# Gate and up as two passes of an expert layer, with filler matmuls in two waits

## Chip, cores and metric

The kernel runs on one core of one Trainium2 chip. The metric is the device time of one execution in microseconds (us); the time before is the median of three runs. Engines are called PE (TensorE matmul), PEld (its weight load), DVE (VectorE), ACT (ScalarE), POOL (GpSimd) and SP (SyncE, which issues nearly all DMAs).

## What is computed

One decoder block for 256 tokens of width 1024, in float32. A mixer (gated short convolution and attention) is followed by a layer norm, and then by a mixture of 32 experts, each a gated MLP of width 256. Each token goes to the two best experts of its best group. The part that matters here:

```python
def hierarchical_moe(x, w_router_group, w_router_expert, w_gate, w_up, w_down):
    ...
    combine = jnp.sum(jax.nn.one_hot(expert_id, N_EXPERTS, dtype=jnp.float32)
                      * gate[..., None], axis=1)
    h = (jax.nn.silu(jnp.einsum('td,edf->tef', xt, w_gate))
         * jnp.einsum('td,edf->tef', xt, w_up)
         * combine[..., None].astype(x.dtype))
    return jnp.einsum('tef,efd->td', h, w_down).reshape(nb_, s_, d_)
```

The gate and up weights of the 32 experts are 32 MB each (1 MB is 1024 KB here), the down weights another 32 MB. All of them are read once.

## The kernel before

The program is written engine by engine, with semaphores; the order on each engine is the order in the text.

The first half (to about 196 us) is the mixer. While it runs, SP already fetches the expert weights that have room: gate and up of the experts 0 to 3 into `gu0`, of 4 to 7 into `gu1`, and down of 0 to 3 into `dn`. There is one buffer for down weights and there are two for gate and up.

Then comes the routing. PE computes the router logits (L1123) and clears four accumulator banks with bf16 zeros (L1136). DVE finds the best group and the two best experts (L803 to L817) and signals `routed`. PE counts the rank of each token within its expert with five small bf16 matmuls (L1141 to L1145). DVE turns ranks into slots, `pick` (L832), and computes how many rounds each quad of experts needs, `bounds` (L853, signal `rounds_done`).

Experts are worked on in quads (`QE` = 4 experts, 8 quads), each quad in rounds of 32 slots per expert. In this case every quad takes one round, so there are 8 rounds; they are numbered 0 to 7 here, like their quads. In a round PE does this, in order:

- gate and up together: 8 contraction chunks, in each of them 4 experts in the four column strips of the array, moving 512 columns (256 of gate, 256 of up) into bank 6 (L1177); it needs `xg`, the gathered tokens, whose first half ACT writes (L600, `xg_a`) and whose second half DVE writes (L859, `xg_v`)
- two transposes of the slot weights (L1183), four filler matmuls (`stay_warm`, L1012)
- two transposes of `hs`, which needs ACT's sigmoid (L607) and two DVE multiplications (L904, L907)
- three filler matmuls, then the down product into banks 4 and 5 (L1204), called y below, which waits for `dn`
- adding the result into the four accumulator banks (L1211)
- the gather of the next round's tokens (L1154), into banks 4 and 5

A float32 matmul is two instructions in the trace, each with a weight load of its own.

SP's order in the expert layer is gate and up of quad q as soon as the pass of quad q - 2 is done (`gu_ps`), then down of quad q - 1 as soon as y of quad q - 2 is done (`y_ps`):

```python
rounds = through(q - 1)
sp.wait_ge(gu_ps, rounds)
load_gu(h, q, range(QE // 2) if last else range(QE))
sp.wait_ge(y_ps, 2 * rounds)
load_dn(q - 1)
if last:
    load_gu(h, q, range(QE // 2, QE))
```

Each of these DMAs moves 1 MB; a quad is 12 of them. The last quad's down weights come as 8 DMAs of half a megabyte (L339). After round 7 DVE, POOL and ACT normalise the rows, and SP writes them out.

Of the kernel before, what the change touches and what calls it, by code (L numbers as in the profile page):

```python
# [58 lines left out]
HALF = 512  # L59
X1_PARTS = TT  # L60

WARM_X, WARM_UNIT, WARM_NORM = 8, 8, 4
WARM_ROUND = 4, 3


def hybrid_block(nc, x, w_in, conv_w, w_out_conv, w_out_attn, w_o, ln1_g, ln1_b,
# [18 lines left out]
    with ctx:  # L85
# [104 lines left out]
        small_in = sem("small_in")  # L190
        raw_in = [sem(f"raw_in{i}") for i in range(NRAW)]
        ln_in = sem("ln_in")
        gu_in = [sem(f"gu_in{i}") for i in range(2)]
        dn_in = sem("dn_in")
        dn_cols_in = [sem(f"dn_cols_in{i}") for i in range(2)]
        out_done = sem("out_done")
# [60 lines left out]
        xg_v = sem("xg_v")  # L257
        put_ps = sem("put_ps")
        put_done = sem("put_done")
        gu_ps = sem("gu_ps")  # L260
        pickw_done = sem("pickw_done")
        sg_done = sem("sg_done")
        hT_ps = sem("hT_ps")
# [35 lines left out]
        @block.sync  # L299
        def _(sp):  # L300
            def load_pair(slot, kind, idx):

                s = raw_in[slot]
                dst = raw[:, slot, :].rearrange("p (k c) -> p k c", k=KC)
                if kind in START:
                    for k in (0, KC // 2):
                        sp.dma_start(dst[:, k:k + KC // 2, :],
                                     win_v[:, k:k + KC // 2, bass.ds(idx * GRP + START[kind], GRP)]
                                     ).then_inc(s, 16)
                elif kind == "ca":  # L310
                    sp.dma_start(dst[:, 0:CC, :], wc_v[:, :, bass.ds(idx * GRP, GRP)]).then_inc(s, 16)
                    sp.dma_start(dst[:, CC:KC, :], wa_v[:, :, bass.ds(idx * GRP, GRP)]).then_inc(s, 16)
                else:
                    for i in range(2):
                        sp.dma_start(dst[:, :, i * P:(i + 1) * P],
                                     wo_v[:, bass.ds(idx * 2 + i, 1), :].rearrange(
                                         "p a (k c) -> p (a k) c", k=KC)).then_inc(s, 16)

            def load_gu(h, q, experts=range(QE)):

                for e in experts:
                    for c, src in ((0, wg_v), (1, wu_v)):
                        sp.dma_start(gu[h][:, e, c, :, :],
                                     src[:, bass.ds(q * QE + e, 1), :, :]).then_inc(gu_in[h], 16)

            def load_dn_one(q, e):

                sp.dma_start(dn[:, bass.ds(e, 1), :, :],  # L328
                             wd_v[:, bass.ds(q * QE + e, 1), :, :]).then_inc(dn_in, 16)

            def load_dn(q):

                for e in range(QE):
                    load_dn_one(q, e)

            def load_dn_cols(h, q):

                for e in range(QE):
                    sp.dma_start(dn[:, e, :, h * HALF:(h + 1) * HALF],  # L339
                                 wd_v[:, q * QE + e, :, h * HALF:(h + 1) * HALF]  # L340
                                 ).then_inc(dn_cols_in[h], 16)

            for t in range(TT):
                sp.dma_start(x1[:, t, :], x_v[:, t, :]).then_inc(x_in, 16)
            ahead = [(e, c) for e in range(QE) for c in range(2)]
            for n in range(PB):
                if n >= NRAW:
                    sp.wait_ge(lo_done, 2 * (n - NRAW + 1))
                load_pair(n % NRAW, *sequence[n])
                if n == 1:  # L350
                    for dst, src in ((wr[:, :, 0:NG], wrg_v), (wr[:, :, NG:NL], wre_v),
                                     (gcol[:, :], gcol_v), (bcol[:, :], bcol_v),
                                     (convw[:, :, 0], convw_v[:, :, 0]), (convw[:, :, 1], convw_v[:, :, 1]),
                                     (convw[:, :, 2], convw_v[:, :, 2])):
                        sp.dma_start(dst, src, allow_slow_non_contiguous=True).then_inc(small_in, 16)  # L355

                if n >= NRAW and n % 3 != 1 and ahead:
                    e, c = ahead.pop(0)
                    sp.dma_start(gu0[:, e, c, :, :], (wg_v, wu_v)[c][:, e, :, :]).then_inc(gu_in[0], 16)
            assert not ahead  # L360
            with sp.Fori(0, JP - 1) as j:
                for i, (kind, idx) in enumerate((("ca", j), ("ga", j + 1), ("gb", j + 1), ("wo", j))):
                    sp.wait_ge(lo_done, UPJ * j + 2 * (PB + i - NRAW + 1))
                    load_pair((PB + i) % NRAW, kind, idx)
                    if i == 1:

                        sp.wait_ge(pv_ps, CC)
                        sp.wait_ge(zl_done, CC)
                        load_dn_one(0, j)
            for n in range(len(sequence) - 2, len(sequence)):  # L370
                sp.wait_ge(lo_done, 2 * (n - NRAW + 1))
                load_pair(n % NRAW, *sequence[n])
            load_dn_one(0, QE - 1)

            for e, ready, count in ((0, unit_done, UNITS - 6),
                                    (1, lo_done, UNITS),
                                    (2, acc_done, 2 * TT), (3, acc_done, 2 * TT)):
                sp.wait_ge(ready, count)
                load_gu(1, 1, [e])

            sp.wait_ge(rounds_done, 1)

            def through(q):

                return sp.value_load(bounds[0:1, bass.ds(q, 1)], min_val=1, max_val=MAX_ROUNDS)

            def load_quad(h, q, last=False):

                rounds = through(q - 1)
                sp.wait_ge(gu_ps, rounds)  # L390
                load_gu(h, q, range(QE // 2) if last else range(QE))
                sp.wait_ge(y_ps, 2 * rounds)
                load_dn(q - 1)
                if last:
                    load_gu(h, q, range(QE // 2, QE))

            with sp.Fori(1, NQ // 2 - 1) as o:
                for h in range(2):
                    load_quad(h, 2 * o + h)
            load_quad(0, NQ - 2)  # L400
            load_quad(1, NQ - 1, last=True)
            sp.wait_ge(y_ps, 2 * through(NQ - 1))
            for h in range(2):
                load_dn_cols(h, NQ - 1)
            for t in range(TT):
                for h in range(2):
                    cols = slice(h * HALF, (h + 1) * HALF)
                    if (t, h) == (TT - 1, 1):
                        sp.wait_ge(last_done, 1)
                    else:  # L410
                        sp.wait_ge(x1_done, X1_PARTS + 2 * t + h + 1)
                    sp.dma_start(out_v[:, t, cols], result[:, t, cols]).then_inc(out_done, 16)
            sp.wait_ge(out_done, 16 * 2 * TT)
# [71 lines left out]
        def _(act):  # L485
# [117 lines left out]

            def compute(n):

                act.wait_ge(gu_ps, n)
                act.activation(sg[:, :], bank[6][:, 0:DE], ACT.Sigmoid).then_inc(sg_done, 1)  # L607
                act.wait_ge(put_ps, n)
                act.activation(put[:, :], bank[7][:, SEQ:2 * SEQ], ACT.Copy).then_inc(put_done, 1)
# [22 lines left out]
        def _(dve):  # L632
# [265 lines left out]
            def compute(c, coming):  # L898
# [5 lines left out]
                dve.tensor_tensor(hs[:, :], sg[:, :], bank[6][:, 0:DE],  # L904
                                  ALU.mult).then_inc(round_link, 1)
                dve.wait_ge(round_link, 2 * c + 2)
                dve.tensor_tensor(hs[:, :], hs[:, :], bank[6][:, DE:2 * DE],  # L907
                                  ALU.mult).then_inc(bank_free[6], 1)
                dve.wait_ge(y_ps, 2 * c + 2)
                dve.tensor_copy(ys[:, HALF:DM], bank[5][:, :]).then_inc(bank_free[5], 1)  # L910
# [37 lines left out]
        def _(pe):  # L948
# [186 lines left out]
            for b in range(2 * TT):  # L1135
                pe.matmul(bank[b][:, :], zeros_b[:, :],  # L1136
                          zeros_b[:, :].unsqueeze(1).to_broadcast([P, HALF // P, P]),
                          start=True, stop=True, skip_group_check=True)
            pe.wait_ge(routed, 1)
            first, second = chosen[:, 0, :], chosen[:, 1, :]  # L1140
            pe.matmul(bank[5][:, 0:NE], before[:, :], first, start=True, stop=True)  # L1141
# [7 lines left out]
            def gather(c):  # L1149

                pe.wait_ge(pick_done, 2 * c + 2)
                for k in range(KC):
# [4 lines left out]
                    if k % 4 == 3:  # L1157
                        mm.then_inc(xg_ps, 1)

            pe.wait_ge(rank_read, 1)  # L1160
            pe.wait_ge(x1p_done, TT)
            gather(0)
            pe.wait_ge(rounds_done, 1)
            def quad(q, first, half, loads, in_columns):
# [3 lines left out]
                    with pe.Fori(first, end) as c:  # L1168
                        pe.wait_ge(xg_a, c + 1)
                        pe.wait_ge(bank_free[6], c + 1)  # L1170
                        pe.wait_ge(gu_in[half], 2 * QE * 16 * loads)
                        for k in range(KC):
                            if k == KC // 2:
                                pe.wait_ge(xg_v, c + 1)
                            for e in range(QE):
                                g = slice(SLOTS * e, SLOTS * (e + 1))
                                mm = pe.matmul(bank[6][g, :], xg[:, k, g], w[:, e, :, k, :],  # L1177
                                               start=(k == 0), stop=(k == KC - 1))
                        mm.then_inc(gu_ps, 1)
                        pe.wait_ge(bank_free[7], c + 1)  # L1180
                        pe.wait_ge(pickw_done, 2 * c + 2)
                        for t in range(TT):
                            mm = pe.transpose(bank[7][:, SEQ + t * P:SEQ + (t + 1) * P],  # L1183
                                              pickw[:, t, :, :].rearrange("p e s -> p (e s)"), ident[:, :])
                        mm.then_inc(put_ps, 1)
                        stay_warm(WARM_ROUND[0], 5)
                        pe.wait_ge(bank_free[6], c + 2)
                        pe.wait_ge(put_done, c + 1)
                        for j in range(FC):
                            mm = pe.transpose(bank[7][:, j * P:(j + 1) * P], hs[:, j::FC],  # L1190
                                              ident[:, :])
                        mm.then_inc(hT_ps, 1)
                        stay_warm(WARM_ROUND[1], 5)
                        pe.wait_ge(bank_free[7], c + 2)
                        for h in range(2):

# [50 lines left out]
```

## Time and profile before

| what | value |
|---|---|
| runs of the kernel | 436.87, 436.94, 439.67 us; median 436.94 us |
| profiled execution: its own time | 436.95 us |
| profiled execution: span, first to last instruction | 435.2 us |
| mean granted TensorE clock over the span | 0.936 |
| busy share of the span: PE, PEld, DVE, ACT, POOL | 86%, 62%, 37%, 30%, 3% |
| DMA: bytes moved, mean rate over the span | 134.75 MB, 310 GB/s |

The span is 1.75 us shorter than the execution's own time; that rest lies before the first instruction and after the last. Times in the rows below are microseconds from the start of the span. The busy shares are means over two halves that have different limits, so that they say little; the rows below are taken stretch by stretch. SPq is SP's sequencer, that is, a DMA being issued.

### The profile page before, as it was taken

The page shows a single profiled execution, that of the slowest core. Times are in us where ns is not written, and L with a number is a line of the kernel's source. Part 1 is how long each engine was busy: PE and PEld are TensorE (multiplying, and loading weights), DVE is VectorE, ACT ScalarE, POOL GpSimd, SP SyncE. Part 2 cuts the span into 40 slices and gives each one's busy share as a digit, 9 for nine tenths or more (in the row PEclk, how much of TensorE's full clock was granted, in tenths as well). Part 3 has the DMA queues.
Part 4 walks back from the last instruction along what each step waited for, and adds up shares of the span by engine and source line. Part 5 has one row for each costly group of instructions (what it writes and reads, how often), then busy time and mean ns, then how long its engine had stood idle before and what let it go on. Part 6 is the DMA issues. An engine that isn't in the chain of part 4 may idle for free.

```text
span 435.2 us, 6918 instructions
## 1 busy us (share of the span) xinstructions
PE 374.5 (86%) x2737; PEld 271.3 (62%) x2737; DVE 162.6 (37%) x334; ACT 131.7 (30%) x225; POOL 11.8 (3%) x34
## 2 busy tenths in 40 slices
PE   7889899999999999995989559579399397499994
PEld 7789898988999999994545215225235153154543
DVE  3444677775455545546722002002002011021216
ACT  4244455544534444345212102102103031021110
POOL 3000000000000000010010000000000000000004
PEclk9999999999999999997999959869879799599999
DMA  8889884646467675979089999999999999999922
GB/s 287 230 292 363 295 289 168 244 161 211 148 212 261 188 265 178 375 302 379 3 291 424 421 420 418 422 419 421 419 419 418 419 421 419 420 413 420 339 94 96
DMA packets 54505, 134.75 MB, mean 310 GB/s; under 512 B 6608, under 2 KB 39376, under 8 KB 42704
## 3 DMA queue, kind: packets, MB, share of 16 engines
q1 hardware_dynamic: 53904, 132.29, 80.4%
q0 software_dynamic: 576, 2.10, 1.2%
q8 instruction: 19, 0.31, 0.3%
q14 instruction: 6, 0.05, 0.0%
HBM read 133.33 MB, written 1.05 MB: 309 GB/s over the span
## 4 chain that ended last, share of the span: by engine, by line
PE 50%; DMA 29%; DVE 9%; SPq 4%; ACT 3%; issue 2%; POOL 1%; DVEq 0%; POOLq 0%; ACTq 0%
DMA dn<-in_w_down 27%; PE bank L961 21%; PE bank L1204 9%; PE bank L1078 5%; PE bank L1177 3%; PE bank L1154 3%; PE bank L1055 3%; SPq L355 2%; PE bank L1211 2%; DVE wl L645 2%; DMA raw<-in_w_in 2%; SPq L328 1%; ACT wh L495 1%; PE bank L1123 1%; PE bank L969 1%
## 5 line engine op out<-in xcount | busy, mean ns | idle before, releaser
L645 DVE TENSOR_TENSOR wl<-raw,wh 128x1024 fp32r<-128x1024 f32 x56 | 68.3, 1224 | 69.2 <-ACT wh L495 69.0
L961 PE MATMUL bank<-xh,wh 128*128 128x256 f32 x288 | 82.9, 288 | 3.8 <-ACT qT L540 2.6
L961 PE MATMUL bank<-xl,wh 128*128 128x256 f32 x288 | 81.5, 283 | 0.0
L961 PE MATMUL bank<-xh,wl 128*128 128x256 f32 x288 | 81.4, 283 | 0.0
L495 ACT ACTIVATE wh<-raw 128x1024 fp32r<-128x1024 f32 x56 | 58.7, 1056 | 66.8 <-PE bank L961 32.5
L1204 PE MATMUL bank<-dn,hT 128*32 128x512 f32 x256 | 40.5, 790 | 38.4 <-DMA dn<-in_w_down 38.4
L961 PEld LDWEIGHTS bank<-xh,wh 128*128 128x128 f32 x288 | 55.2, 192 | 6.5 <-issue 4.8
L1177 PE MATMUL bank<-gu,xg 128*32 128x512 f32 x512 | 56.6, 594 | 0.0
L961 PEld LDWEIGHTS bank<-xl,wh 128*128 128x128 f32 x288 | 55.2, 192 | 0.2 <-issue 0.2
L961 PEld LDWEIGHTS bank<-xh,wl 128*128 128x128 f32 x288 | 55.2, 192 | 0.0
L1204 PEld LDWEIGHTS bank<-dn,hT 128*32 128x32 f32 x256 | 10.2, 139 | 62.5 <-issue 62.1
L910 DVE COPY ys<-bank 128x512 f32<-128x512 f32 x8 | 5.5, 691 | 89.1 <-PE bank L1204 89.1
L1154 PEld LDWEIGHTS bank<-pick,x1p 128*128 128x128 f32 x288 | 34.9, 199 | 5.2 <-issue 3.8
L1177 PEld LDWEIGHTS bank<-gu,xg 128*32 128x32 f32 x512 | 15.8, 110 | 35.1 <-issue 34.3
L1154 PE MATMUL bank<-pick,x1p 128*128 128x128 f32 x288 | 35.1, 282 | 1.2 <-DVE pick L832 1.2
L1211 PE MATMUL bank<-ys,put 128*128 128x512 f32 x64 | 29.6, 605 | 0.0
L859 DVE TENSOR_SCALAR xg<-bank,gcol,bcol 128x128 f32<-128x128 f32 x32 | 10.9, 404 | 47.6 <-PE bank L1154 47.6
L600 ACT ACTIVATE xg<-bank,bcol,gcol 128x128 f32<-128x128 f32 x32 | 12.0, 456 | 53.3 <-PE bank L1154 53.3
L614 ACT ACTIVATE ys<-bank 128x512 f32<-128x512 f32 x8 | 4.8, 597 | 64.6 <-PE bank L1204 64.6
L1211 PEld LDWEIGHTS bank<-ys,put 128*128 128x128 f32 x64 | 11.5, 189 | 18.5 <-issue 18.5
L1012 PE MATMUL bank<-ident 128*128 128x128 f32 x144 | 20.9, 292 | 1.6 <-POOL ident L430 1.6
L1012 PEld LDWEIGHTS bank<-ident 128*128 128x128 f32 x144 | 19.2, 208 | 1.6 <-POOL ident L430 1.6
(184 smaller groups left out, 418.2 us busy)
## 6 DMA issues: line engine op xcount, KB each, us to landing
gu<-in_w_gate SPq DMA_DIRECT2D x32, 1024.0 KB, 15.2
gu<-in_w_up SPq DMA_DIRECT2D x32, 1024.0 KB, 17.2
dn<-in_w_down SPq DMA_DIRECT2D x28, 1024.0 KB, 18.3
raw<-in_w_in SPq DMA_DIRECT2D x40, 512.0 KB, 4.8
raw<-in_w_o SPq DMA_DIRECT2D x8, 512.0 KB, 4.8
dn<-in_w_down SPq DMA_DIRECT2D x8, 512.0 KB, 8.3
raw<-in_w_out_conv SPq DMA_DIRECT2D x4, 512.0 KB, 3.6
raw<-in_w_out_attn SPq DMA_DIRECT2D x4, 512.0 KB, 4.6
```

The lines of the kernel that those rows point to most:

```text
L495: act.activation(wh[:, s, :].rearrange("p (k c) -> p k c", k=KC), raw[:, pair % NRAW, :].rearrange("p (k c) -> p k c", k=KC) [:, :, n % 2 ...
L600: ins = act.activation(xg[:, k, :], bank[4][:, k * P:(k + 1) * P], ACT.Identity, scale=gcol[:, k:k + 1], bias=bcol[:, k:k + 1])
L645: dve.tensor_tensor(wl[:, s, :].rearrange("p (k c) -> p k c", k=KC), raw[:, pair % NRAW, :].rearrange("p (k c) -> p k c", k=KC) [:, :, n % ...
L859: ins = dve.tensor_scalar(xg[:, k, :], bank[5][:, k % 4 * P:(k % 4 + 1) * P], gcol[:, k:k + 1], bcol[:, k:k + 1], ALU.mult, ALU.add)
L961: mm = pe.matmul(dst, w[:, k, :], v[:, i, :], start=(i == 0 and w is h and v is high_in), stop=(i == len(ks) - 1 and w is l))
L1012: pe.matmul(bank[b][:, 0:P], ident[:, :], ident[:, :], start=True, stop=True)
L1055: mm = pe.matmul(dst, v[:, k, t * P:(t + 1) * P], w[:, s:s + 2, ws], start=(k == 0 and v is xh and w is wh), stop=(k == KC - 1 and v is xl))
L1078: mm = pe.matmul(bank[2 * t + h][:, :], v[:, m, t * P:(t + 1) * P], w[:, s, h * HALF:(h + 1) * HALF], start=False, stop=True, skip_group_c ...
L1154: mm = pe.matmul(bank[4 + k // 4][:, (k % 4) * P:(k % 4 + 1) * P], x1p[:, t, k, :], pick[:, t, :, :].rearrange("p e s -> p (e s)"), start= ...
L1177: mm = pe.matmul(bank[6][g, :], xg[:, k, g], w[:, e, :, k, :], start=(k == 0), stop=(k == KC - 1))
L1204: mm = pe.matmul(bank[4 + h][g, :], hT[:, j, g], dn[:, e, j, h * HALF:(h + 1) * HALF], start=(j == 0), stop=(j == FC - 1))
L1211: pe.matmul(bank[2 * t + h][:, :], put[:, t * P:(t + 1) * P], ys[:, h * HALF:(h + 1) * HALF], start=False, stop=True, skip_group_check=Tru ...
```

## The change

The pass over gate and up is split. PE first does the gate product of all 8 chunks (256 columns per matmul) into bank 6 and signals `gate_ps`; then it waits for the up weights and does the up product into bank 5 and signals `up_ps`. The sigmoid waits for `gate_ps` alone, the second multiplication of DVE for `up_ps`. SP loads the four gate weights of a quad after `gate_ps`, the four up weights after `up_ps`. In the last quad the down weights of the quad before go between gate and up. The fillers within a round write bank 4, as bank 5 is now in use. Two fillers are new: 26 matmuls ahead of PE's wait for `routed`, and 4 ahead of its wait for `rank_read`.

```diff
+WARM_ROUTE = 26, 4
...
             def load_quad(h, q, last=False):
                 rounds = through(q - 1)
-                sp.wait_ge(gu_ps, rounds)
-                load_gu(h, q, range(QE // 2) if last else range(QE))
+                sp.wait_ge(gate_ps, rounds)
+                load_gate(h, q)
+                if not last:
+                    sp.wait_ge(up_ps, rounds)
+                    load_up(h, q)
                 sp.wait_ge(y_ps, 2 * rounds)
                 load_dn(q - 1)
                 if last:
-                    load_gu(h, q, range(QE // 2, QE))
+                    sp.wait_ge(up_ps, rounds)
+                    load_up(h, q)
...
-                act.wait_ge(gu_ps, n)
+                act.wait_ge(gate_ps, n)
                 act.activation(sg[:, :], bank[6][:, 0:DE], ACT.Sigmoid).then_inc(sg_done, 1)
...
                 dve.wait_ge(round_link, 2 * c + 2)
-                dve.tensor_tensor(hs[:, :], hs[:, :], bank[6][:, DE:2 * DE],
+                dve.wait_ge(up_ps, c + 1)
+                dve.tensor_tensor(hs[:, :], hs[:, :], bank[5][:, 0:DE],
                                   ALU.mult).then_inc(bank_free[6], 1)
...
+            stay_warm(WARM_ROUTE[0])
             pe.wait_ge(routed, 1)
...
+            stay_warm(WARM_ROUTE[1])
             pe.wait_ge(rank_read, 1)
             pe.wait_ge(x1p_done, TT)
             gather(0)
...
-                        pe.wait_ge(gu_in[half], 2 * QE * 16 * loads)
+                        pe.wait_ge(gate_in[half], QE * 16 * loads)
                         for k in range(KC):
                             if k == KC // 2:
                                 pe.wait_ge(xg_v, c + 1)
                             for e in range(QE):
                                 g = slice(SLOTS * e, SLOTS * (e + 1))
-                                mm = pe.matmul(bank[6][g, :], xg[:, k, g], w[:, e, :, k, :],
+                                mm = pe.matmul(bank[6][g, 0:DE], xg[:, k, g], w[:, e, 0, k, :],
                                                start=(k == 0), stop=(k == KC - 1))
-                        mm.then_inc(gu_ps, 1)
+                        mm.then_inc(gate_ps, 1)
+                        pe.wait_ge(up_in[half], QE * 16 * loads)
+                        for k in range(KC):
+                            for e in range(QE):
+                                g = slice(SLOTS * e, SLOTS * (e + 1))
+                                mm = pe.matmul(bank[5][g, 0:DE], xg[:, k, g], w[:, e, 1, k, :],
+                                               start=(k == 0), stop=(k == KC - 1))
+                        mm.then_inc(up_ps, 1)
...
-                        stay_warm(WARM_ROUND[0], 5)
+                        stay_warm(WARM_ROUND[0], 4)
...
-                        stay_warm(WARM_ROUND[1], 5)
+                        stay_warm(WARM_ROUND[1], 4)
```

The helpers `load_gate` and `load_up` issue the same 1 MB DMAs as `load_gu`, four of a kind in a row where gate and up alternated before.

## Rows read from the trace of the kernel before

**Rows 1.** The page: rate of all DMA in 40 equal slices of 10.88 us.

```profile
GB/s 287 230 292 363 295 289 168 244 161 211 148 212 261 188 265 178 375 302 379 3 291 424 421 420 418 422 419 421 419 419 418 419 421 419 420 413 420 339 94 96
```

**Rows 2.** Stretches: busy us and instructions per engine, granted clock, DMA share, GB/s.

```profile
195.00:200.30 5.30, 5.28 (x44) 4.55 (x43) 2.93 (x12) 4.49 (x5) 0.71 (x2) 1.00 0.90 362
205.80:207.40 1.60, 1.57 (x7) 1.60 (x8) 1.39 (x7) 0.00 (x0) 0.00 (x0) 0.50 0.10 41
207.40:209.20 1.80, 1.80 (x12) 1.80 (x11) 1.57 (x5) 0.00 (x0) 0.00 (x0) 0.59 0.00 0
345.50:375.50 30.00, 21.89 (x157) 10.63 (x158) 3.87 (x12) 4.49 (x9) 0.00 (x0) 0.84 1.01 419
411.50:421.80 10.30, 10.15 (x91) 4.13 (x83) 0.84 (x2) 1.70 (x4) 0.00 (x0) 1.00 0.46 172
```

**Rows 3.** The chain that ended last, in order of time: start, us, what.

```profile
109.86 20.15 PE bank L961 x168
...
227.58 27.59 DMA dn<-in_w_down
...
315.54 6.62 PE bank L1204 x32
...
345.55 5.28 PE bank L1204 x32
...
375.49 5.63 PE bank L1204 x32
```

**Rows 4.** Waits of PE, 200 to 436 us: total us, times, longest.

```profile
PE bank L1204 <- DMA dn<-in_w_down: 38.4, 5, 9.4
```

**Rows 5.** Timeline of the routing and round 0: start, us, engine, line, operation [idle before].

```profile
199.25 1.03 PE L1136 MATMUL bank<-zeros_b 128*128 128x512 bf16 x4
...
204.27 0.21 PE L1141 MATMUL bank<-chosen,before 128*128 128x32 bf16 x1 [3.99 <-DVE chosen L817]
...
205.83 5.26 PE L1154 MATMUL bank<-pick,x1p 128*128 128x128 f32 x32 [1.25 <-DVE pick L832]
...
209.34 1.50 ACT L600 ACTIVATE xg<-bank,bcol,gcol 128x128 f32<-128x128 f32 x4 [4.73 <-PE bank L1154]
...
211.02 7.07 PE L1177 MATMUL bank<-gu,xg 128*32 128x512 f32 x64
211.20 1.36 DVE L859 TENSOR_SCALAR xg<-bank,gcol,bcol 128x128 f32<-128x128 f32 x4 [2.19 <-PE bank L1154]
...
218.31 0.35 SPq L323 DMA_DIRECT2D gu<-in_w_gate  x1
```

**Rows 6.** Timeline of round 7, with the gather before it.

```profile
404.94 3.73 PE L1154 MATMUL bank<-pick,x1p 128*128 128x128 f32 x32
...
406.93 1.50 ACT L600 ACTIVATE xg<-bank,bcol,gcol 128x128 f32<-128x128 f32 x4 [6.51 <-PE bank L1154]
408.61 7.07 PE L1177 MATMUL bank<-gu,xg 128*32 128x512 f32 x64
...
415.89 1.06 PE L1012 MATMUL bank<-ident 128*128 128x128 f32 x8
...
416.62 0.42 DVE L907 TENSOR_TENSOR hs<-hs,bank 128x256 f32<-128x256 f32 x1
...
417.10 0.51 PE L1190 MATMUL bank<-ident,hs 128*128 128x128 f32 x2 [0.15 <-DVE hs L907]
```

**Rows 7.** Timeline of the first microseconds, PE: the fillers at the start.

```profile
1.56 3.78 PE L1012 MATMUL bank<-ident 128*128 128x128 f32 x16 [1.56 <-POOL ident L430]
...
8.28 1.95 PE L1012 MATMUL bank<-ident 128*128 128x128 f32 x16
```

**Rows 8.** Timeline of 211.00 to 211.35 us: the first pass begins.

```profile
211.01 0.16 PEld L1177 LDWEIGHTS bank<-gu,xg 128*32 128x32 f32 x8
211.02 0.64 PE L1177 MATMUL bank<-gu,xg 128*32 128x512 f32 x4
```

**Rows 9.** Timeline of PE, 70 to 110 us: attention's product with two column strips.

```profile
79.57 0.87 PE L1004 MATMUL bank<-pT,vv 128*64 128x256 f32 x8
```

More of the change, by code:

```diff
@@ L60 @@
 X1_PARTS = TT
-WARM_X, WARM_UNIT, WARM_NORM = 8, 8, 4
+WARM_X, WARM_UNIT = 8, 8
+WARM_ROUTE = 26, 4
 WARM_ROUND = 4, 3
@@ L192, in hybrid_block @@
         ln_in = sem("ln_in")
-        gu_in = [sem(f"gu_in{i}") for i in range(2)]
+        gate_in = [sem(f"gate_in{i}") for i in range(2)]
+        up_in = [sem(f"up_in{i}") for i in range(2)]
         dn_in = sem("dn_in")
@@ L259, in hybrid_block @@
         put_done = sem("put_done")
-        gu_ps = sem("gu_ps")
+        gate_ps = sem("gate_ps")
+        up_ps = sem("up_ps")
         pickw_done = sem("pickw_done")
@@ L317, in load_pair, with load_gate, load_up @@
                                          "p a (k c) -> p (a k) c", k=KC)).then_inc(s, 16)
-            def load_gu(h, q, experts=range(QE)):
+            def load_gate(h, q, experts=range(QE)):
                 for e in experts:
-                    for c, src in ((0, wg_v), (1, wu_v)):
-                        sp.dma_start(gu[h][:, e, c, :, :],
-                                     src[:, bass.ds(q * QE + e, 1), :, :]).then_inc(gu_in[h], 16)
+                    sp.dma_start(gu[h][:, e, 0, :, :],
+                                 wg_v[:, bass.ds(q * QE + e, 1), :, :]).then_inc(gate_in[h], 16)
+            def load_up(h, q, experts=range(QE)):
+                for e in experts:
+                    sp.dma_start(gu[h][:, e, 1, :, :],
+                                 wu_v[:, bass.ds(q * QE + e, 1), :, :]).then_inc(up_in[h], 16)
             def load_dn_one(q, e):
@@ L358, in _ @@
                     e, c = ahead.pop(0)
-                    sp.dma_start(gu0[:, e, c, :, :], (wg_v, wu_v)[c][:, e, :, :]).then_inc(gu_in[0], 16)
+                    sp.dma_start(gu0[:, e, c, :, :], (wg_v, wu_v)[c][:, e, :, :]
+                                 ).then_inc((gate_in, up_in)[c][0], 16)
             assert not ahead
@@ L378, in _ @@
                 sp.wait_ge(ready, count)
-                load_gu(1, 1, [e])
+                load_gate(1, 1, [e])
+                load_up(1, 1, [e])
             sp.wait_ge(rounds_done, 1)
```

## Prediction

> **What bounds the kernel now.** I read the DMA rate over the span first [rows 1]. Up to slice 18 it swings between 148 and 379 GB/s; slice 19 (206.7 to 217.6 us) has 3 GB/s; from slice 21 to slice 36 it stands at 413 to 424. So the mixer is not DMA-bound, there is a hole while the routing and the first pass run, and the expert layer is. The stretches confirm it: between two arrivals of down weights lie 30.00 us at a DMA share of 1.01 and 419 GB/s, and 12 MB (12.58 million bytes) at 419 GB/s take 30.0 us, while PE works 21.9 of them [rows 2]. Third, the chain: the steps of the expert layer are a DMA of down weights, a y of PE, the next DMA, five times over, the first from 227.58 us and the last y of this kind at 375.49 [rows 3]; PE's waits say the same, five waits of y for `dn`, none in rounds 6 and 7 [rows 4]. From 375.49 on the chain is PE alone: y of round 5, then rounds 6 and 7. DMA is done before the end: in 411.5 to 421.8 us it moves 172 GB/s x 10.3 us = 1.8 MB, which is 4.2 us at 419, so it ends near 415.7 [rows 2], ahead of the last y (near 418.2, 1.1 us after the transposes of `hs` [rows 6]).
>
> From this follow two rules. What makes SP's first load of the expert layer earlier (218.31 us [rows 5]) moves every arrival up to 375.49 by the same amount. What PE saves or loses in rounds 6 and 7 counts in full, and in rounds 1 to 4 not at all.
>
> **The change part by part.**
>
> *The filler ahead of `routed`.* PE's zeros end at 200.28 us (their last start some 0.2 us earlier), and `routed` releases PE at 204.27 [rows 5]: it idles for 3.99 us. A filler is two instructions. At the full clock 16 of them take 1.95 us; with some 0.29 us for the last one's own length that is 1.66 / 15 = 0.111 us each. At the low clock 16 take 3.78 us, 0.23 us each [rows 7]. The granted clock was 1.00 (2.4 GHz) up to 200.3 us with PE busy without a break [rows 2], so the filler starts at the full clock, at 200.1, and 52 x 0.111 = 5.8 us end at 205.9. It overshoots the wait: the rank matmuls start 1.6 us late. DVE's work between them and the gather, 1.56 us by the two starts [rows 5], moves along: the gather starts at 207.4 instead of 205.83.
>
> What that buys: the first gather ran at 0.50 and 0.59 of the clock (0.50 is 1.2 GHz) after the two idle stretches [rows 2], and its first half reached ACT 3.51 us after its start; the gather of round 7 at the full clock took 1.99 us for it [rows 5, 6]. So ACT starts at 209.4 instead of 209.34, and the pass 1.68 us later (the same offset in both rounds), at 211.08 instead of 211.02. The filler gives the gather 1.5 us and takes 1.6 from the routing: about +0.06 us. The 4 new fillers ahead of `rank_read` last 8 x 0.111 = 0.9 us in a wait of 1.25 us [rows 5], which DVE's picks hide; without that cover they would cost their 0.9.
>
> *The split pass.* 64 instructions of 512 columns in four strips took 7.07 us [rows 5, 6]: 16 groups of four, (7.07 - 0.64) / 15 = 0.429 us a group, where 0.64 is a group's own length [rows 8]. A pass of 256 columns has as many groups of half the streaming, 0.214 us each. Gate then ends at 15 x 0.214 plus a group's length less half its streaming (0.64 - 0.21 = 0.43), 3.6 us after its start, and both passes together take 7.07 again if a pair of weight load and matmul can be served every 0.0535 us. The trace doesn't show such a stream. Bounds: the first four pairs of a pass start within 0.64 - 0.59 = 0.05 us, 0.016 us a pair, and eight weight loads, two groups, lie within 0.16 us [rows 8]; on the other side 168 pairs of the mixer (256 columns, full width, streaming 0.107) come every 20.15 / 168 = 0.120 us [rows 3], 0.013 more than their streaming. Eight pairs in two strips of 64 columns come in 0.87 us; less about 0.27 for the last one, 0.086 us each, but there streaming itself is most of it [rows 9]. I take the first bound, as it is the same instruction in the same strips: no price. With 0.013 us per group of 32 it would be 0.4 us per round, 0.2 of it ahead of `gate_ps`.
>
> Gate's second half waits for `xg_v`, now 1.7 us after the start instead of 3.4: in round 0 at 211.08 + 1.7 = 212.8. The gather ends at 207.4 + 3.73 = 211.1, DVE's four steps start some 0.1 us later and take 1.36 [rows 5, 6]: 212.6. Covered with 0.2 us to spare; if that cover goes, it costs what is missing. The wait for `up_in` has behind it everything left of the round on PE; the weights are there long before (loaded a quad ahead), except in round 7, where the up weights are the last before `dn`, the place that half of them had before.
>
> *SP's release.* Before, the first load was issued at 218.31, 0.22 us after the pass ended (211.02 + 7.07 = 218.09) [rows 5]. Now it follows gate: 211.08 + 3.6 + 0.22 = 214.9, 3.4 us earlier. SP's new wait for `up_ps` has the four up loads and the four down loads of a quad behind it; it ends 3.4 us after the first, while the gate loads feed DMA for 4.19 MB / 419 GB/s = 10 us, so the queue doesn't run dry. Down of quad 1 still waits for y of round 0; its last load was issued at 227.58 [rows 3], when by the new times the 8 MB ahead of it still need to about 235. In the last quad down of quad 6 is behind 4 MB as before. All arrivals move by -3.4 us.
>
> *The transposes of `hs`.* Before: sigmoid and two multiplications after the pass; L907 ends at 417.04, transposes at 417.10 [rows 6]. Now sigmoid and the first multiplication lie beside the up pass; after it DVE has one multiplication, 0.42 us. What is late next is PE itself: its fillers start at 415.89 and are eight, the slot behind them is at 415.89 + 8 x 0.111 = 416.78. That is 0.32 us per round, 0.64 us for rounds 6 and 7.
>
> *Sum*, against the profiled execution's 436.95 us (the median is 436.94): -3.4 for the release, -0.64 for the tail, +0.1 for small bubbles between passes (an estimate; bounds 0 and 0.8 for the two rounds): **433.0 us**. One term has a width that the change doesn't steer: y of round 5 starts after an idle PE, at the low clock, and such y took 5.28 to 6.62 us [rows 3]; mine is the 5.63 of this execution, so -0.35 to +1.0. Together with the bounds of the split pass, and 0.6 us to either side for offsets that I carry from one round to another and for where the filler starts, the case alone spans 431.9 to 435.5.
>
> **The rivals.**
>
> *Slower: the pairs don't come fast enough.* If PE serves a pair every p us and p is above 0.0535, a pass takes 64 x (p - 0.0535) more. The release loses that once, the two tail rounds four times: 320 x (p - 0.0535) against a gain of 3.94, so it turns at p = 0.066. With the 0.086 of the two strips: +10.4, 443.4 us. With the mixer's 0.120 it would be 454. For it: no stream of the trace is shorter than 0.086. Against: those are held up by streaming or by 128-column loads, and the start of a pass shows 0.016. The Trainium skill has a figure that speaks for it: "TensorE: Matmul & The Clock Gate", Back-to-back issue gap, gives about 81 ns per matmul for a sustained stream of load and matmul pairs at 128 columns; read as a floor for these pairs, p = 0.081 would make it 441.8 us. This case's trace has only the 0.016 us of four pairs against it, and no long stream of such pairs [rows 8].
>
> *The filler runs at the low clock.* If the clock falls during it, 52 x 0.23 = 12 us end at 212.1, the routing is 7.8 us late, the gather stays slow, and the release comes 7.8 - 3.45 = 4.4 us later than before: 440.8 us. Against it: the second row of fillers at the start ran at 0.111 us [rows 7].
>
> *The early release is absorbed*, so that the change doesn't do what it is built for: the DMA then isn't what spaces the arrivals, and only the tail's 0.5 us is left: 436.4 us. The 419 GB/s without a gap speak against it [rows 1, 2].
>
> *The filler ends with the wait*, because fillers come faster than in the rows: the full 1.6 us of the warm gather is gained as well, 431.4 us. No row shows such fillers.
>
> **How the numbers follow.** Chances: forecast 0.78, slow pairs 0.09, cold filler 0.03, absorbed 0.06, fast filler 0.04. About 1% is what a measurement of this kernel can tell (its three runs span 0.6%). 1% faster is 432.57, inside the forecast's own spread and 0.4 us below its middle: a third of its weight, 0.26, and the fast filler make 0.30. Slower by over 1% (441.3) needs the slow pairs or worse, 0.10. The rest, 0.60, is within 1%. The range, 431.4 to 436.0, takes in the forecast's span, the fast filler and most of the way to the absorbed case.
>
> **What would show it.** In the profile after: 52 fillers between the zeros and the rank matmuls, and the first rank matmul near 205.9, not at 204.27; the gather of round 0 at clock 1.00 in about 3.7 us; a gate pass of 3.6 us, up behind it without a gap, 7.1 us for both; the first gate load of SP near 214.9; y of round 5 released near 372.1; 8.2 us from the start of round 7's pass to its transposes of `hs`, where it was 417.10 - 408.61 = 8.5 [rows 6]. The prediction is wrong if the two passes take over 8 us, if the filler delays the ranks by much more or less than 1.6 us, or if the arrivals don't keep their 30.0 us.

## The result, and the profile after

The changed kernel takes 434.41 us (median of 7 runs, 432.79 to 436.44) against 437.02 us (7 runs, 436.87 to 439.67): a ratio of 0.9923, 95% interval 0.9895 to 0.9951. Once more, beside other kernels, it was 0.9912 (0.9884 to 0.9940). The forecast of 433.0 was 0.991 of before. The profiled execution took 433.29 us, its span is 431.2 us.

First the timeline of the routing and round 0 after the change, the counterpart of [rows 5]: start, us, engine, line, operation, idle before.

```profile
198.87 1.03 PE L1152 MATMUL bank<-zeros_b 128*128 128x512 bf16 x4
...
199.74 5.97 PE L1028 MATMUL bank<-ident 128*128 128x128 f32 x52
...
205.54 0.18 PE L1158 MATMUL bank<-chosen,before 128*128 128x32 bf16 x1
...
207.07 3.81 PE L1171 MATMUL bank<-pick,x1p 128*128 128x128 f32 x32 [0.27 <-DVE pick L847]
...
209.13 1.51 ACT L615 ACTIVATE xg<-bank,bcol,gcol 128x128 f32<-128x128 f32 x4 [4.91 <-PE bank L1171]
...
210.81 3.66 PE L1195 MATMUL bank<-gu,xg 128*32 128x256 f32 x64
...
214.29 3.64 PE L1202 MATMUL bank<-gu,xg 128*32 128x256 f32 x64
...
214.69 2.10 SPq L325 DMA_DIRECT2D gu<-in_w_gate  x4
...
217.99 1.80 SPq L331 DMA_DIRECT2D gu<-in_w_up  x4
```

The mixer, which the change doesn't touch, ended 0.38 us earlier in this execution (zeros at 198.87, before at 199.25), so I count from the zeros. The ranks come 6.67 us after them, where they came 5.02: the 52 filler instructions overshoot by 1.65 us. The gather is 1.45 us shorter. Gate starts at 11.94 against 11.77. Up follows 3.48 us behind gate, and both end 7.12 us after gate's start. SP's first load comes 15.82 us after the zeros instead of 19.06: 3.24 us earlier.

The chain that ended last, y of the rounds 1 to 5 (the counterpart of [rows 3]). The start of such a y is called an arrival below, as PE waits there for the last of the quad's down weights:

```profile
251.99 5.76 PE bank L1229 x32
...
281.93 6.15 PE bank L1229 x32
...
311.85 6.55 PE bank L1229 x32
...
341.78 5.25 PE bank L1229 x32
...
372.81 5.05 PE bank L1229 x32
```

From arrival to arrival: 29.94, 29.92, 29.93, and then 31.03 us, where the last interval before was 29.94. And the timeline of round 7, PE and DVE (the counterpart of [rows 6]):

```profile
404.98 3.66 PE L1195 MATMUL bank<-gu,xg 128*32 128x256 f32 x64
...
408.45 3.64 PE L1202 MATMUL bank<-gu,xg 128*32 128x256 f32 x64
...
412.23 0.42 DVE L923 TENSOR_TENSOR hs<-hs,bank 128x256 f32<-128x256 f32 x1 [2.68 <-PE bank L1202]
412.29 1.06 PE L1028 MATMUL bank<-ident 128*128 128x128 f32 x8
413.19 0.40 PE L1215 MATMUL bank<-ident,hs 128*128 128x128 f32 x2
...
414.18 3.64 PE L1229 MATMUL bank<-dn,hT 128*32 128x512 f32 x32
```

The y of round 7 before the change:

```profile
418.20 3.64 PE L1204 MATMUL bank<-dn,hT 128*32 128x512 f32 x32
```

DVE's multiplication ends at 412.65, and the transposes start at 413.19, right behind the fillers. From the start of the pass to the transposes it is 8.21 us instead of 8.49, and to y 9.20 instead of 9.59.

The account of the span, 435.2 to 431.2 us: mixer -0.38, first load -3.24, last interval and its small neighbours +0.94 (the first load moved by 3.62, the last arrival by 375.49 - 372.81 = 2.68), y of round 5 5.05 instead of 5.63, -0.58, and 0.38 for each of the two last rounds, -0.76. That is -4.0. The mixer's part and most likely that of y of round 5 are chance: the zeros started between 198.1 and 200.1 us in the profiles of this case, and the cold y of round 5 took 4.9 to 6.3 us. The time outside the span grew from 1.75 to 2.09 us.

### The profile page after: what moved, and what is told of

Its sections match the earlier page's. It is cut to its first block, busy times and chain, and to the rows that moved or that the text cites. A ratio compares the mean times of both kernels' runs of the same rounds, so it can differ in the third digit from the quotient of the medians.

```text
span 431.2 us, 8070 instructions
## 1 busy us (share of the span) xinstructions
PE 377.2 (87%) x3309; PEld 292.5 (68%) x3309; DVE 162.7 (38%) x334; ACT 132.2 (31%) x225; POOL 11.8 (3%) x34
## 4 chain that ended last, share of the span: by engine, by line
PE 51%; DMA 31%; DVE 8%; ACT 3%; SPq 2%; issue 2%; POOL 1%; POOLq 0%; DVEq 0%; ACTq 0%
DMA dn<-in_w_down 27%; PE bank L977 20%; PE bank L1229 9%; PE bank L1094 5%; DMA raw<-in_w_in 5%; PE bank L1071 3%; PE bank L1171 3%; DVE wl L660 3%; PE bank L1028 2%; PE bank L1236 2%; PE bank L1195 2%; PE bank L1202 2%; ACT wh L510 2%; SPq L336 1%; PE bank L1139 1%
## 5 line engine op out<-in xcount | busy, mean ns | idle before, releaser
L1229 PE MATMUL bank<-dn,hT 128*32 128x512 f32 x256 | 39.5, 772 | 38.3 <-DMA dn<-in_w_down 38.3
L1171 PEld LDWEIGHTS bank<-pick,x1p 128*128 128x128 f32 x288 | 33.5, 192 | 4.3 <-issue 4.3
L1171 PE MATMUL bank<-pick,x1p 128*128 128x128 f32 x288 | 33.7, 275 | 0.3 <-DVE pick L847 0.3
L1028 PE MATMUL bank<-ident 128*128 128x128 f32 x204 | 27.9, 288 | 1.6 <-POOL ident L445 1.6
L1195 PE MATMUL bank<-gu,xg 128*32 128x256 f32 x512 | 29.3, 380 | 0.0
L1202 PE MATMUL bank<-gu,xg 128*32 128x256 f32 x512 | 29.1, 379 | 0.0
L1028 PEld LDWEIGHTS bank<-ident 128*128 128x128 f32 x204 | 26.1, 203 | 1.7 <-POOL ident L445 1.6
## 6 DMA issues: line engine op xcount, KB each, us to landing
gu<-in_w_up SPq DMA_DIRECT2D x32, 1024.0 KB, 21.5
```

Source lines behind the costliest of these rows:

```text
L1028: pe.matmul(bank[b][:, 0:P], ident[:, :], ident[:, :], start=True, stop=True)
L1171: mm = pe.matmul(bank[4 + k // 4][:, (k % 4) * P:(k % 4 + 1) * P], x1p[:, t, k, :], pick[:, t, :, :].rearrange("p e s -> p (e s)"), start= ...
L1195: mm = pe.matmul(bank[6][g, 0:DE], xg[:, k, g], w[:, e, 0, k, :], start=(k == 0), stop=(k == KC - 1))
L1202: mm = pe.matmul(bank[5][g, 0:DE], xg[:, k, g], w[:, e, 1, k, :], start=(k == 0), stop=(k == KC - 1))
L1229: mm = pe.matmul(bank[4 + h][g, :], hT[:, j, g], dn[:, e, j, h * HALF:(h + 1) * HALF], start=(j == 0), stop=(j == FC - 1))
```

## The experiments

Each ratio is to the kernel before, run beside it on the same chip (its medians there: 437.8 to 438.4 us).

**The split alone.** Only the fillers ahead of the two waits are left out.

```diff
-WARM_ROUTE = 26, 4
+WARM_ROUTE = 0, 0
```

> The changed kernel without the two new fillers ahead of the routing's waits. My theory (the early release of the gate buffer is the gain, the 26 fillers pay back what they cost): PE idles again before the ranks, the first gather is slow again, the first gate load is issued within 0.3 us of the changed kernel's 15.8 us after the zeros' start, and the time is that of the changed kernel within 0.5 us (434.4). Rival (the warm gather is the gain): back to 437 us.

Measured: 435.26 us, ratio 0.9914 (0.9879 to 0.9948). The ratio is that of the changed kernel (0.9923 and 0.9912), so all of the gain that the runs can show is there without the fillers. But the timeline differs from what I expected:

```profile
199.85 1.03 PE L1152 MATMUL bank<-zeros_b 128*128 128x512 bf16 x4
...
206.43 6.52 PE L1171 MATMUL bank<-pick,x1p 128*128 128x128 f32 x32 [1.25 <-DVE pick L847]
212.88 3.66 PE L1195 MATMUL bank<-gu,xg 128*32 128x256 f32 x64
...
216.76 0.35 SPq L325 DMA_DIRECT2D gu<-in_w_gate  x1
```

The gather took 6.52 us, where it took 5.26 in the execution before; the clock came back later, as two stretches show (busy us per engine, granted clock, DMA share, GB/s), the first of this kernel, the second of the kernel before:

```profile
210.00:211.50 1.50, 1.50 (x9) 1.50 (x9) 0.00 (x0) 1.27 (x4) 0.00 (x0) 0.50 0.00 0
```

```profile
209.20:211.00 1.80, 1.80 (x17) 1.69 (x16) 0.00 (x0) 1.64 (x5) 0.00 (x0) 1.00 0.00 0
```

The first load is 16.91 us after the zeros, 1.1 later than with the fillers, not within 0.3.

**The fillers alone**, in the kernel before, with gate and up still one pass.

```diff
+WARM_ROUTE = 26, 4
...
+            stay_warm(WARM_ROUTE[0])
             pe.wait_ge(routed, 1)
...
+            stay_warm(WARM_ROUTE[1])
             pe.wait_ge(rank_read, 1)
```

> The kernel before with only the two fillers added, gate and up still in one pass. My theory: within 0.5 us of before (437.0), the ranks about 1.6 us later and the gather 1.5 us shorter. Rival (the warm gather is the gain): 433.5 to 435 us.

Measured: 436.72 us, ratio 0.9961 (0.9935 to 0.9987), by the ratio 1.7 us less than before (0.6 to 2.8), by the medians 1.4. The ranks come 6.67 us after the zeros and the pass 11.94, as in the changed kernel. So the fillers do gain on the average of executions; against the one execution before they lose 0.17. The two gains don't add up: beside the split the fillers gain nothing that the runs can show. Why isn't shown.

**18 fillers in place of 26.**

```diff
-WARM_ROUTE = 26, 4
+WARM_ROUTE = 18, 4
```

> The changed kernel with 18 fillers ahead of the wait for the experts in place of 26; 36 instructions of 0.111 us end 4.0 us after they start, where the choice of experts is ready 4.1 us after. My theory (26 overshoot by 1.6 us): the ranks start 1.6 us earlier, the gather stays at the full clock, the first gate load is 1.6 us earlier and the time 1.3 to 1.6 us shorter than the changed kernel's: 432.8 to 433.1. Rival (the overshoot is hidden by other work, or the clock falls again before the gather): 434.4 us or more.

```profile
199.70 1.03 PE L1152 MATMUL bank<-zeros_b 128*128 128x512 bf16 x4
200.57 4.18 PE L1028 MATMUL bank<-ident 128*128 128x128 f32 x36
204.72 0.19 PE L1158 MATMUL bank<-chosen,before 128*128 128x32 bf16 x1
...
206.26 3.81 PE L1171 MATMUL bank<-pick,x1p 128*128 128x128 f32 x32 [0.27 <-DVE pick L847]
...
213.88 2.14 SPq L325 DMA_DIRECT2D gu<-in_w_gate  x4
```

Measured: 432.82 us, ratio 0.9888 (0.9838 to 0.9938). The ranks come 5.02 us after the zeros, the gather still takes 3.81, the first load comes after 14.18 us, 1.64 earlier than with 26. The overshoot was on the path, as forecast. The ratio's interval overlaps with the changed kernel's; what shows the 1.6 us is the timeline.

**Gate held back.** SP loads gate only after the up pass; the rest of the change stays.

```diff
-                sp.wait_ge(gate_ps, rounds)
+                sp.wait_ge(up_ps, rounds)
                 load_gate(h, q)
```

> The changed kernel, but SP loads gate as well only after the up pass (as before the change); the split, the second bank and the fillers stay. My theory: the first load of the expert layer comes 3.3 us later, all arrivals with it, 437.5 to 438 us, that is, slower than before by what the fillers cost less the 0.7 us of the two last rounds. Rival (the arrivals are not spaced by DMA, the release is absorbed): 434.4 us as changed.

Measured: 437.27 us, ratio 0.9988 (0.9961 to 1.0015): without the early release nothing is left that can be measured. The first load now waits for both passes:

```profile
212.47 3.66 PE L1195 MATMUL bank<-gu,xg 128*32 128x256 f32 x64
...
219.80 2.13 SPq L325 DMA_DIRECT2D gu<-in_w_gate  x4
```

From the start of the pass to the load it is 7.33 us instead of 3.88, so the release itself is worth 3.45 us. But in this profile the filler ran slowly as well. The stretches, as above:

```profile
197.00:199.00 2.00, 2.00 (x20) 2.00 (x20) 0.03 (x1) 2.00 (x2) 0.00 (x0) 0.97 1.04 434
199.00:201.00 2.00, 2.00 (x8) 1.07 (x7) 1.62 (x10) 1.98 (x1) 0.00 (x0) 0.50 0.98 406
201.00:203.00 2.00, 2.00 (x14) 2.00 (x14) 1.79 (x9) 1.28 (x1) 0.00 (x0) 0.68 1.04 438
```

The clock fell to 0.50 (1.2 GHz) with PE busy all the time, in the zeros and the first fillers, right after the router logits of 36 columns. The ranks came 8.32 us after the zeros, 1.65 later than in the changed kernel's profile. So the cold filler, one of my rivals, does occur in some executions (in two of the twelve profiles that have the new fillers), but smaller: the ranks are 3.3 us later than before the change, where the rival had the routing 7.8 us late, and the gather stayed fast (3.81 us). How often it occurs in the runs without a profile isn't known, so that part of the 0.9988 may be its doing.

**The changed kernel again** (no edit), and **gate of quad 7 held back**, to explain the last interval.

```diff
-                sp.wait_ge(gate_ps, rounds)
+                sp.wait_ge(up_ps if last else gate_ps, rounds)
```

> The changed kernel as it is, once more, beside the others of this call. In its profile the arrivals of down weights were 29.9 us apart up to the last one, which came after 31.0. If that is a property of the kernel, the last interval is 30.7 to 31.3 us again; if it was chance, 29.9. The ratio to before should be 0.990 to 0.994.

> The changed kernel, but in the last quad SP loads gate only after the up pass, 3.5 us later (the other quads keep the early release). My theory: gate of quad 7, issued early, takes DMA time ahead of the end of the down weights of quad 5, for which PE waits; held back, the last interval is 29.9 us and the time about 1 us shorter than the changed kernel of this call. Rival (the long last interval has another cause): no difference within 0.5 us, last interval still near 31.

Measured: 434.05 us (0.9912) with a last interval of 31.22 us, so that the long interval is no chance; and 434.35 us (0.9922, 0.9892 to 0.9952) with gate of quad 7 held:

```profile
312.38 5.71 PE L1229 MATMUL bank<-dn,hT 128*32 128x512 f32 x32 [8.20 <-DMA dn<-in_w_down]
342.31 6.10 PE L1229 MATMUL bank<-dn,hT 128*32 128x512 f32 x32 [7.80 <-DMA dn<-in_w_down]
373.03 6.10 PE L1229 MATMUL bank<-dn,hT 128*32 128x512 f32 x32 [8.20 <-DMA dn<-in_w_down]
```

The last interval is still 30.72. My theory fell.

**Fillers ahead of y of round 5**, where PE idles for the last arrival.

```diff
-                        stay_warm(WARM_ROUND[1], 4)
+                        stay_warm(WARM_LAST_WAIT if q == NQ - 3 else WARM_ROUND[1], 4)
```

`WARM_LAST_WAIT` is 36.

> The changed kernel with 36 fillers in place of 3 ahead of the down product of round 5 alone, where PE idles some 9 us. My theory: that product runs at the full clock, 3.6 us instead of 4.9 to 6.6, and as the chain is PE alone from there, the time is 1.3 to 2 us shorter than the changed kernel of this call. Rival (the tail is bound by the last weights' DMA, which ends some 2 us before PE needs it): under 0.5 us.

```profile
343.06 5.95 PE L1230 MATMUL bank<-dn,hT 128*32 128x512 f32 x32 [7.96 <-DMA dn<-in_w_down]
374.51 3.64 PE L1230 MATMUL bank<-dn,hT 128*32 128x512 f32 x32 [1.72 <-DMA dn<-in_w_down]
```

Measured: 432.41 us, 0.9874 (0.9848 to 0.9900), 1.6 us less than the changed kernel beside it. The two ratios' intervals overlap a little (0.9884 to 0.9900); what shows the gain is y, 3.64 us. The six runs lie within 431.7 to 433.8, where the changed kernel's ten lay within 432.5 to 436.7; the next kernels don't bear that out.

**Combinations.** All three edits (18 fillers, gate of quad 7 held, 36 fillers), and the two without the held gate:

> The changed kernel with 18 fillers ahead of the choice of experts, gate of quad 7 held back, and 36 fillers ahead of the down product of round 5. If the three terms add (1.5, 1.0 and 1.5 us), the time is 3.5 to 4.2 us below the changed kernel of this call, near 0.982 of before. Rival (the tail then meets the last DMA): 2.5 us or less.

> The changed kernel with 18 fillers ahead of the choice of experts and 36 ahead of the down product of round 5; all gate loads early. If holding back gate of quad 7 does nothing, this equals the kernel with all three edits within its interval, near 0.985 of before, and the runs scatter less than the changed kernel's, as the product that starts cold at a varying clock is gone. Rival (holding back did help): 1 us slower than that kernel.

Measured: 430.88 us (0.9868, 0.9825 to 0.9912) and 431.02 us (0.9863, 0.9822 to 0.9904). The held gate does nothing, and the sum of three terms that I expected isn't reached: 430.88 is 3.2 us below the changed kernel beside it (434.05), which is what 1.5 for the 18 fillers and 1.6 for the 36 give. The version with these two has the lowest ratio of all; it is clearly faster than before, and its interval overlaps with the changed kernel's (0.9884 to 0.9940) only between 0.9884 and 0.9904. The smaller scatter that I expected didn't come: the six runs of each spread over 6.2 and 5.5 us, more than the changed kernel's 4.25, though this y is warm in both. And little more can be saved ahead of the end: with all three edits the last down weights landed at 412.44 us, and the second half of y of round 7, which needs them, started at 413.17, 0.7 us later; in the changed kernel 414.18 and 415.92, 1.7 us.

**Gate of quad 6 held back** alone.

```diff
-            load_quad(0, NQ - 2)
+            load_quad(0, NQ - 2, held=True)
```

With `held`, SP waits for `up_ps` ahead of that quad's gate.

> The changed kernel with gate of quad 6 alone held back until the up pass; gate of quad 7 early. The last interval of down weights was 30.7 to 31.5 us in every kernel with early gates, 29.9 in the one that holds all of them. If quad 6's early gate is what lets later weights go ahead of the down weights of quad 5, the last interval is 29.9 and the time about 1 us shorter; rival (it is the early release in the quads before, or all together): still near 31.

Measured: 435.28 us, 0.9941 (0.9912 to 0.9969), last interval 372.60 - 341.75 = 30.85 us. Not quad 6 either.

**Narrow gate passes**, to see how fast pairs of weight load and matmul can come: gate is cut into two passes of 128 columns.

```diff
+                        for part in range(2):
+                            cols = slice(part * DE // 2, (part + 1) * DE // 2)
...
-                                mm = pe.matmul(bank[6][g, 0:DE], xg[:, k, g], w[:, e, 0, k, :],
+                                    mm = pe.matmul(bank[6][g, cols], xg[:, k, g], w[:, e, 0, k, cols],
```

> The changed kernel with its gate pass cut again into two passes of 128 columns, so that a pair of weight load and matmul would have to come every 0.027 us to keep the pass at 3.6 us. If pairs have a floor near 0.05 us, the gate pass grows to 6.5 us or more; near 0.08, to over 10. If the four strips' loads (0.03 us each, one after the other) just fit beside the streaming, it stays at 3.6 to 4.2.

Round 7 of this kernel, PE alone:

```profile
408.34 1.08 PE L1197 MATMUL bank<-gu,xg 128*32 128x128 f32 x32
409.87 2.83 PE L1197 MATMUL bank<-gu,xg 128*32 128x128 f32 x96 [0.45 <-DVE xg L874]
412.52 1.46 PE L1204 MATMUL bank<-gu,xg 128*32 128x256 f32 x18
414.89 2.79 PE L1204 MATMUL bank<-gu,xg 128*32 128x256 f32 x46 [0.91 <-issue]
```

With some 0.28 us for the last one's own length, 96 pairs come every (2.83 - 0.28) / 95 = 0.027 us. Up starts 4.2 us after gate, with a wait of 0.45 in gate for `xg_v`, the second half of `xg`, which is now needed too early. The pairs come twice as fast as the change needs, and no more than the streaming of 128 columns (a group of four took 0.429 us with 512 columns, so 0.107 with 128, 0.027 a pair): even here the trace shows no floor of the pairs themselves. The Trainium skill, "TensorE: Matmul & The Clock Gate", Back-to-back issue gap, gives about 0.081 us for pairs at 128 columns; by this trace that is no floor for strips of 32 columns. The time was 438.97 us (one run). In the up pass of rounds 2, 3, 6 and 7 PE now stops for 0.3 to 0.9 us with nothing to wait for in the profile but issue. Each of these stops began 1.6 to 2.1 us after the start of a fetch of instructions; that PE waited for these is not shown.

**Fewer instructions.** The narrow kernel showed what the long interval goes with. Its intervals were 31.43 us ahead of the fourth arrival and 29.95 ahead of the last: the slip had moved. What moves with it is the fetching of instructions, a queue of its own on the same DMA engines. It is counted here from SP's first load of the expert layer, with which DMA starts again after the hole (the restart). The row of that queue (fetches, MB, share), first in the changed kernel from its first load to the last arrival:

```profile
q8 instruction: 9, 0.15, 0.4%
```

then with gate held, from the first load to the last arrival (29.93 us):

```profile
q8 instruction: 8, 0.13, 0.3%
```

and in the narrow kernel, from the first load to the fourth arrival:

```profile
q8 instruction: 9, 0.15, 0.5%
```

| kernel | fetches up to the last arrival | last interval, us |
|---|---|---|
| before | 6 | 29.94 |
| fillers alone | 6 | 29.94 |
| gate held | 8 | 29.93 |
| changed, twice | 9, 9 | 31.03, 31.22 |
| split alone | 9 | 31.27 |
| 18 fillers | 9 | 30.75 |
| gate of quad 7, of quad 6 held | 9, 9 | 30.72, 30.85 |
| the three with 36 fillers ahead of y of round 5 | 10 | 31.44 to 31.45 |

The trace also holds, outside the views, when the 16 parts of a load are reported as done, one by each of the 16 DMA engines; it doesn't name the engine. In the changed kernel the last load ahead of the y of rounds 1, 2, 3 and 4 is reported by 14, 12, 10 and 8 engines close together, and by 2, 4, 6 and 8 some 1.2 to 1.7 us later. The fetches by then are as many: 2, 4, 6, 8. At the last arrival, after the ninth, eight engines are late, and one of them (372.68 against 371.57) is late a second time; PE waits for that one. Before the change, 1, 2, 3, 5 and 6 engines are late at the five arrivals, with as many fetches by then. The kernel with gate held has ten fetches one arrival later, and there two reports are late twice: its down weights of quad 6 arrive 21.5 us after those of quad 5, before 19.9. So I tried to take the ninth fetch out, with the fillers of rounds 0 to 5 left out and 18 ahead of the experts.

```diff
-                        stay_warm(WARM_ROUND[0], 4)
+                        stay_warm(WARM_ROUND[0] if q >= NQ - 2 else 0, 4)
...
-                        stay_warm(WARM_ROUND[1], 4)
+                        stay_warm(WARM_ROUND[1] if q >= NQ - 2 else 0, 4)
```

> The changed kernel with 18 fillers ahead of the choice of experts (as in the run with 18) and without the fillers within rounds 0 to 5, some 170 instructions of PE fewer before the last arrival; rounds 6 and 7 keep theirs. In all profiles so far the long interval is the one in which the ninth 16 KB fetch of instructions since DMA's restart falls; with 6 or 8 fetches up to the last arrival (before, fillers only, gate held) there is none. My theory (each fetch sets one more DMA engine back by about 1 us, and the ninth meets one that is back already): 8 fetches up to the last arrival, its interval 29.9 us, and about 1 us less than with 18 fillers alone, 431.5 to 432. Rival (the early gate loads lengthen it in another way): 30.7 to 31.5 us again, and 432.8.

Measured: 433.19 us, 0.9882 (0.9851 to 0.9913), last interval 372.10 - 340.75 = 31.35 us, and still 9 fetches up to it. The edit was too small to take the ninth out, so that this run doesn't test the cause; it fits it. Its profile is the second one with a cold filler (the third line is a stretch, as above):

```profile
198.14 1.67 PE L1152 MATMUL bank<-zeros_b 128*128 128x512 bf16 x4
199.60 5.24 PE L1028 MATMUL bank<-ident 128*128 128x128 f32 x36
...
199.00:201.00 2.00, 2.00 (x9) 1.74 (x8) 1.76 (x11) 1.98 (x2) 0.00 (x0) 0.50 1.00 418
...
213.82 2.26 SPq L325 DMA_DIRECT2D gu<-in_w_gate  x4
```

The 18 fillers took 5.24 us instead of 4.18, and the first load came 15.68 us after the zeros, 1.5 later than in the other kernel with 18.

## Why the prediction was right, and where it was off

*The release* was forecast at -3.4 us and measured at -3.24 from the zeros and at 3.45 against gate held; holding gate back gives up all of the measurable gain (0.9988), the cold filler aside. That a gain at SP's first load moves the arrivals by as much held for the first four: 3.3, 3.7, 3.7 and 3.8 us, where the load had moved by 3.62.

*"All arrivals move by -3.4 us" failed for the last one.* It is the sentence of the prediction that was wrong, and the last arrival is the one that counts; by the prediction's own sign (arrivals that don't keep their 30.0 us) this step failed. The arrival moved by 2.7 instead of 3.6 us: a fourth of the release was absorbed, though not by the rival's mechanism, as DMA does space the arrivals. Shown by the traces: at 420 GB/s, as before, the last interval moved 31.03 x 0.420 = 13.0 MB where 12.6 belong to it, so that other weights went ahead on the engines that weren't late; late engines, one per instruction fetch; the ninth fetch since DMA's restart in every kernel that has the long interval, in whichever interval it falls. Not shown: that the interval is short again in this kernel when that fetch is taken away. By the counts, two things put the ninth fetch ahead of the last arrival: the code that the change adds (PE's instructions in the trace went from 2 x 2737 to 2 x 3309), and the earlier start of DMA, which has one fetch more behind it: with gate held, the same code has 8.

*That the profiled execution came within 0.3 us of the forecast is partly luck.* The 0.94 us that the last interval cost was made up for by -0.38 of the mixer and -0.58 of y of round 5, which the change doesn't touch. The medians, 437.02 and 434.41, are 2.6 us apart, where 3.9 was forecast.

*The filler* was forecast at +0.06 and its overshoot at 1.6. The overshoot is 1.65, on the path, and 18 fillers take it back. The worth of the warm gather was mis-sized: I took the cold gather's length from one execution (5.26 us); in another it was 6.52, as the clock comes back at another moment. In the runs the fillers alone gain 0.6 to 2.8 us, beside the split nothing that can be seen. The rival with the fast fillers is refuted by the rows (52 in 5.97 us, 0.111 each); the cold filler occurs, at 1.65 and 1.5 us.

*The split pass* costs nothing, as forecast: 7.12 us for both against 7.07. The slow pairs are refuted, by 0.054 us a pair here and 0.027 in the narrow kernel. The cover of `xg_v` held in round 0: gate took 3.66.

*The tail* was forecast at 0.32 us a round and gave 0.38: 0.28 at the transposes of `hs`, and y follows them 0.1 sooner, which the prediction didn't have. The estimate of 0.1 for bubbles wasn't needed. That DMA ends near 415.7 us before the change was read too early: the last down weights landed at 417.60, still 2.3 us ahead of the second half of y, so that the conclusion, a tail bound by PE, held.

*y of round 5* came out at 5.05 us, just below its bounds of 5.28 to 6.62, and at 6.15 when run again: 1.1 of the 1.5 us between the spans of these two executions. That it makes the scatter of the runs isn't shown, as the runs of two of the three kernels with this y warm scatter as much. Cold, its length lay between 4.9 and 6.3 us in the profiles of this case, and the last interval between 30.7 and 31.5 in the kernels that have the long one; the change steers neither on purpose.

## What to carry to other kernels

Where a stage is bound by transfers, find the one wait that starts them and the one arrival that PE's last stretch hangs on; what moves the first is worth as much as it moves the second, and that has to be read at the second. A filler that is meant for a wait should end with the wait: count its instructions at both clock levels, and take the cold cost that it avoids from several executions. Here a last wait of 9 us, ahead of the stretch on PE that ends the kernel, was a good place for a filler: y behind it took 3.64 us instead of 5 to 6.

## What the runs showed of the hardware

Each 16 KB fetch of instructions set one of the 16 DMA engines back by 1.0 to 1.7 us, and with work always queued it stayed back (2, 4, 6 and 8 late reports at the first four arrivals of the changed kernel, after as many fetches). Read from these counts, eight fetches in a row met eight different engines and the ninth one of these again: there one report was late twice, 372.68 against 371.57. PE started these y 0.13 to 0.14 us after the latest report.

Pairs of a 32-column weight load and a 128-column matmul in four strips came every 0.027 us over 96 pairs; in four of eight rounds PE stopped for 0.3 to 0.9 us on issue in the next pass.

In two profiles (gate held, and the one with fewer fillers) the granted clock fell to 0.50 (1.2 GHz) in the stretch of 199 to 201 us, with PE busy without a gap, after 36-column matmuls behind 128-column weight loads; with the fillers of 128 columns running it came back in the stretch of 201 to 203 us (0.68 and 0.80 on the mean). In the ten other profiles with the new fillers the ranks came on time after the same matmuls; what decides it isn't shown.
